# Delta rule: the squares of the convolved queries and keys on ScalarE instead of GpSimd

## The chip, the cores and the metric

The kernel runs on one core of one Trainium2 chip. The metric is the time of one execution in device microseconds (us); before the change the median of 3 runs is 2529.41 us (2528.31 to 2530.09). The engines are called TensorE (PE in the profile), VectorE (DVE), ScalarE (ACT), GpSimd (POOL) and SyncE (SP).

## What is computed

The reference is an encoder block: 512 tokens and 16 learned meta tokens in front, 1024 channels, a retention branch and a gated delta-rule branch side by side, merged by gates, and behind them an expert-retrieval layer. The change is in the delta-rule branch. Cut to what matters:

```python
qkv = silu(depthwise_conv(concat([q, k, v]), conv_w))   # 5 taps over the tokens
q, k, v = split(qkv)
q = l2norm(q.reshape(B, L, 8, 128)) * 128 ** -0.5        # x * rsqrt(sum(x*x) + 1e-6)
k = l2norm(k.reshape(B, L, 8, 128))
g = -exp(a_log) * softplus(a + dt_bias);  beta = sigmoid(bgate)
for d in (forward, backward):                            # per head: chunks, a triangular solve, a scan
    out += chunked_gated_delta(q, k, v, g[d], beta[d])
o = rms_norm(out, norm_g) * silu(z)
```

The squares that are moved are the x*x of the two l2norms, for one head 128 channels by 528 tokens each (of the queries' 16 meta tokens none is needed).

## The kernel before

The stage `delta_net` (line 1050) takes the eight heads one after another, channels on the 128 partitions and tokens along the free axis, all in float32 but for the projections. While a head is being solved and scanned, the next one is prepared. Each engine has its order written out by hand (`pe_order`, `act_order`, `dve_order` at lines 1128 to 1136): parts in capitals prepare the next head ("following"), parts in small letters work on this one. The function `run` first does the preparation of head 0 on its own (the opening), then a loop of seven turns, each with this head's parts and the preparation of the next, and at last the eighth head without preparation. Engines meet only at semaphores; each engine takes its instructions in order, so a wait holds up all that stands behind it.

The preparation of a head goes so. TensorE projects queries, keys and values (PROJ_Q, PROJ_K, PROJ_V; three bfloat16 products per pair, since a float32 weight is split into a rounded half and a rest). ScalarE copies each projection into `dn_conv_in` (lines 1420 and 1423). VectorE convolves: CONV_0 (queries), CONV_1 (keys) and CONV_2 (values) are each a scaling step (line 1630) and four multiply-and-add steps (line 1632), which read two tiles and follow one another by a semaphore. ScalarE applies Silu to the result (line 1433, SILU_0 to SILU_2), in place in `dn_conv_out`. GpSimd squares queries and keys (lines 1523, 1526, 1527) into `dn_squares`; TensorE sums the squares over the channels in SUMS (line 1275), which waits for `sq_ready`; ScalarE takes roots (LENGTHS, lines 1461 to 1466), VectorE makes reciprocals and diagonal matrices (SCALES), and TensorE spreads them.

The weights of the next head but one pass at the same time. SyncE loads a slice of 128x1024 float32, ScalarE writes the rounded half (`weights.hi`, line 209, the parts SPLIT_Q, SPLIT_K, SPLIT_V and split_z), and GpSimd the rest (`weights.lo`, line 214), which waits for the rounded half alone (`hi_done`). GpSimd has no order of parts: in each turn it does the products of this head (lines 1541 to 1554), the rest of the gate's weights, the squares of the next head, and then the rests of three slices (queries, keys, values), in this order.

This head's part in the same stretch is the solve: at each of seven levels TensorE multiplies (line 1300), VectorE masks the product into `dn_lx` (line 1686, `masks`), TensorE multiplies again (line 1312), VectorE subtracts (line 1697, `grow`), TensorE turns the result (line 1329) and ScalarE copies it back (line 1480, `turn`). In `dve_order` masks1 stands directly behind CONV_1, and the first three steps of CONV_2 (CONV_2.0 to CONV_2.2) stand ahead of masks2.

Of the kernel before, what the change touches and what calls it, by code (L numbers as in the profile page):

```python
# [18 lines left out]
ACT = mybir.ActivationFunctionType  # L19
# [9 lines left out]
META = 16  # L29
TOK = SEQ + META  # L30
# [99 lines left out]
def sbuf(nc, ctx, name, shape, dtype=F32):  # L130
    return ctx.enter_context(nc.sbuf_tensor(name, shape, dtype))
# [918 lines left out]
def delta_net(core, weights, a, hT, yT, ident, setup):  # L1050

    nc = core.nc
    NC5 = NT + 1
    with ExitStack() as ctx:
# [10 lines left out]
        cv = sbuf(nc, ctx, "dn_conv_out", [P, 3, TOK])  # L1065
        qk = sbuf(nc, ctx, "dn_q_k", [P, 2, TOK])
        expb = sbuf(nc, ctx, "dn_exp_b", [P, 2, SEQ])
        sq_meta = sbuf(nc, ctx, "dn_squares_meta", [P, META])
# [11 lines left out]
        sq = sbuf(nc, ctx, "dn_squares", [P, 2, NT, P])  # L1080
# [18 lines left out]
        s = {n: core.sem("dn_" + n) for n in names}  # L1099
# [53 lines left out]
        def out(name):  # L1153
            return core.banks[(early if name in early.place else bk).bank(name)]
# [5 lines left out]
        def by_chunk(ap):  # L1160
            return ap.rearrange("p (c n) -> p c n", c=NT)

        def over_chunks(ap):
            return ap.unsqueeze(1).broadcast_to([ap.shape[0], NT, ap.shape[-1]])
# [17 lines left out]
        with nc.Block() as block:  # L1182
            @block.sync
            def _(sp):
                sp.dma_start(masks[:, :, :, :], a["masks"]).then_inc(s["tables_in"], 16)
                sp.dma_start(norm_g[:, :], a["dn_norm_g"]).then_inc(s["tables_in"], 16)

                with sp.Fori(0, DH) as h:
                    for g in range(4):
                        weights.load(sp, h * 4 + (4 + g), g, True)  # L1190
# [223 lines left out]
            def _(act):  # L1414
                def following(part, hn, at_start):
                    if part in ("PROJ_Q", "PROJ_K", "PROJ_V"):
                        name = part[-1].lower()
                        i = "qkv".index(name)
                        early.wait_full(act, name, hn)
                        early.reads(name, nc.scalar.activation(pre[:, i, 2:2 + HALF], out(name)[:, 0:HALF],  # L1420
                                                               ACT.Copy))
                        early.wait_full(act, f"pm{i}", hn)
                        early.reads(f"pm{i}", nc.scalar.activation(pre[:, i, 2 + HALF:2 + TOK],  # L1423
                                                                   out(f"pm{i}")[:, 0:HALF], ACT.Copy))
                    elif part.startswith("SPLIT"):

                        i = "QKV".index(part[-1])
                        early.wait_full(act, f"pm{i}", hn)
                        weights.hi(act, 4 * hn + (4 + i), i, 0)
                    elif part.startswith("SILU"):  # L1430
                        i = int(part[-1])
                        act.wait_ge(s["conv_ready"], 3 * hn + (i + 1))
                        nc.scalar.activation(cv[:, i, :], cv[:, i, :], ACT.Silu).then_inc(s["silu_ready"], 1)
                    elif part == "EXP_B":

                        if not at_start:

                            act.wait_ge(s["qd_ready"], 2 * hn)
                        for i, d in enumerate(DIRS):
                            early.wait_full(act, "b" + d, hn)  # L1440
                            nc.scalar.activation(expb[:, i, :], out("b" + d)[:, :], ACT.Exp)\
                                .then_inc(s["expb_ready"], 1)
                    elif part == "EXP_DECAY":
                        for name in ("bf", "bb", "bm"):
                            early.wait_read(act, name, hn)
                        nc.scalar.activation(dec[:, :, :, :], dec[:, :, :, :], ACT.Exp)\
                            .then_inc(s["dec_ready"], 1)
                        nc.scalar.activation(decm[:, :], decm[:, :], ACT.Exp).then_inc(s["dec_ready"], 1)
                    elif part == "UNIT_COPY":
                        for name, dst in (("tk", k_tok), ("tv", v_tok)):  # L1450
                            bk.wait_full(act, name, hn)
                            bk.reads(name, nc.scalar.activation(dst[:, 0:NT, :], by_chunk(out(name)[:, :]),
                                                                ACT.Copy))
                        bk.wait_full(act, "tm", hn)
                        nc.scalar.activation(v_tok[0:META, NT, :], out("tm")[0:META, 0:P], ACT.Copy)
                        bk.reads("tm", nc.scalar.activation(k_tok[0:META, NT, :], out("tm")[0:META, P:2 * P],
                                                            ACT.Copy))
                    elif part == "LENGTHS":

                        early.wait_full(act, "ss", hn)  # L1460
                        nc.scalar.activation(inv_len[:, 0:NT], out("ss")[:, 0:NT], ACT.Sqrt, bias=eps[:, 0:1],
                                             scale=float(DK))
                        nc.scalar.activation(inv_len[0:META, 2 * NC5 - 1:2 * NC5],
                                             out("ss")[0:META, 2 * NC5 - 1:2 * NC5], ACT.Sqrt,
                                             bias=eps[0:META, 1:2])
                        early.reads("ss", nc.scalar.activation(
                            inv_len[:, NC5:NC5 + NT], out("ss")[:, NC5:NC5 + NT], ACT.Sqrt, bias=eps[:, 1:2]))
# [50 lines left out]

            @block.gpsimd
            def _(pool):  # L1520
                def squares(hn):
                    pool.wait_ge(s["silu_ready"], 3 * hn + 1)
                    nc.gpsimd.tensor_tensor(sq[:, 0, :, :], by_chunk(cv[:, 0, META:TOK]),
                                            by_chunk(cv[:, 0, META:TOK]), ALU.mult).then_inc(s["sq_ready"], 1)
                    pool.wait_ge(s["silu_ready"], 3 * hn + 2)
                    nc.gpsimd.tensor_tensor(sq_meta[:, :], cv[:, 1, 0:META], cv[:, 1, 0:META], ALU.mult)
                    nc.gpsimd.tensor_tensor(sq[:, 1, :, :], by_chunk(cv[:, 1, META:TOK]),
                                            by_chunk(cv[:, 1, META:TOK]), ALU.mult).then_inc(s["sq_ready"], 1)

                weights.lo(pool, 4, 0, 0)  # L1530
                squares(0)
                for g in range(1, 3):
                    weights.lo(pool, 4 + g, g, 0)
                pool.wait_ge(s["tables_in"], 32)

                def turn(h, more):

                    pool.wait_ge(s["expb_ready"], 2 * h + 2)
                    early.wait_read(pool, "nq", h)
                    for i in range(2):  # L1540
                        nc.gpsimd.tensor_tensor(qd[:, i, :], expb[:, i, :], qk[:, 0, META:TOK], ALU.mult)\  # L1541
                            .then_inc(s["qd_ready"], 1)

                    early.wait_read(pool, "kk", h)
                    bk.wait_read(pool, "kkm", h)
                    for i in range(2):
                        nc.gpsimd.tensor_tensor(lp[:, i, :, :], lt[:, i, :, :], over_chunks(masks[:, i, 0, :]),
                                                ALU.mult).then_inc(s["paired_ready"], 1)
                    nc.gpsimd.tensor_tensor(lpm[:, :], ltm[0:META, 0:META], masks[0:META, 0, 0, 0:META],
                                            ALU.mult).then_inc(s["paired_ready"], 1)  # L1550

                    bk.wait_read(pool, "qk", h)
                    for i, keep in enumerate((upper, lower)):
                        nc.gpsimd.tensor_tensor(attn[:, i, :, :], attn[:, i, :, :],
                                                over_chunks(keep[:, :]), ALU.mult).then_inc(s["attn_ready"], 1)

                    weights.lo(pool, h * 4 + 7, 3, 0)
                    if more:
                        squares(h + 1)
                        for g in range(3):  # L1560
                            weights.lo(pool, h * 4 + (8 + g), g, 0)

                with pool.Fori(0, DH - 1) as h:
                    turn(h, True)
                turn(DH - 1, False)

            @block.vector
# [1436 lines left out]
```

## Time and profile before

| what | value |
| --- | --- |
| median of 3 runs | 2529.41 us |
| the profiled execution | 2528.02 us, span 2526.2 us, mean granted clock 0.987 |
| TensorE busy | 2390.7 us (95%) |
| VectorE busy | 1714.8 us (68%) |
| ScalarE busy | 1007.9 us (40%) |
| GpSimd busy | 940.7 us (37%) |
| the delta rule | about 528 to 1176 us of the span |
| squares on GpSimd, 8 of each | 1.35, 0.21 and 1.04 us |
| one table load on ScalarE | 1.28 us; in a loop head one for each of Silu, Exp and Sqrt |

The busy shares are means over stages with different limits; what counts in the delta rule is read from its own stretch. A row of the timeline has the start, the duration, the engine, the line, the operation with out<-in, the shapes and the count of instructions that were merged, and in brackets the idle time of the engine ahead of it with what ended it. Several instructions that follow one another are merged into one row, whose duration is that of all; the rows of single instructions come from the same view over narrow windows.

### The profile page before, as it was taken

How to read it: one execution, taken by the hardware profiler on the slowest of the kernel's cores; microseconds unless marked ns; L12 is line 12 of the kernel's file. 1: busy time of each engine (PE TensorE's matmuls, PEld its weight loads, DVE VectorE, ACT ScalarE, POOL GpSimd, SP SyncE). 2: the span in 40 equal slices, each digit the busy share in tenths (PEclk: the TensorE clock that was granted, in tenths of full speed). 3: DMA queues.
4: the chain of work that ended last, by engine and by line, in shares of the span. 5: the costliest groups of instructions: out<-in, count | busy, mean ns of one | idle time of the engine just before them, and what ended most of it. 6: DMA issues, size and time to landing. Idle time of an engine off the chain costs nothing. (4 is left out here: it accounts for less than half of the span.)

```text
span 2526.2 us, 44777 instructions
## 1 busy us (share of the span) xinstructions
PE 2390.7 (95%) x14900; PEld 1447.1 (57%) x14993; DVE 1714.8 (68%) x3600; ACT 1007.9 (40%) x1759; POOL 940.7 (37%) x612
## 2 busy tenths in 40 slices
PE   7999998979999999988999999998999999999998
PEld 6444444448878888875465555554666544444443
DVE  7535422037777778763260778887999689999887
ACT  4422332223333334322222344334999634443331
POOL 4321331313221212311522467876777432222220
PEclk9999999999999999999999999999999999999999
DMA  5321322221110011002323388887999699999994
GB/s 207 103 67 33 100 67 73 67 73 35 34 32 9 25 33 33 8 0 67 100 84 117 126 263 274 290 277 242 350 390 405 212 368 388 388 389 374 361 352 155
DMA packets 174318, 440.40 MB, mean 174 GB/s; under 512 B 17408, under 2 KB 83584, under 8 KB 174096
## 3 DMA queue, kind: packets, MB, share of 16 engines
q1 hardware_dynamic: 132752, 288.20, 32.7%
q0 software_dynamic: 36864, 134.23, 15.4%
q10 hardware_dynamic: 4608, 16.78, 1.6%
q8 instruction: 50, 0.82, 0.1%
q14 instruction: 44, 0.36, 0.0%
HBM read 395.11 MB, written 44.04 MB: 174 GB/s over the span
## 5 line engine op out<-in xcount | busy, mean ns | idle before, releaser
L2045 POOL TENSOR_TENSOR hid_u_lo<-hid_u,hid_u_hi 128x1024 bf16<-128x1024 f32 x128 | 287.8, 2249 | 183.2 <-ACT hid_u_hi L2029 177.6
L150 PE MATMUL bank<-hT_hi,hid_u_hi 128*128 128x384 bf16 x1024 | 335.5, 328 | 20.0 <-POOL hid_u_lo L2045 11.2
L150 PE MATMUL bank<-hT_lo,hid_u_hi 128*128 128x384 bf16 x1024 | 335.5, 328 | 0.0
L150 PE MATMUL bank<-hT_hi,hid_u_lo 128*128 128x384 bf16 x1024 | 335.5, 328 | 0.0
L214 POOL TENSOR_TENSOR w_shared_lo<-w_raw,w_shared_hi 128x1024 bf16<-128x1024 f32 x72 | 158.0, 2210 | 393.6 <-ACT w_shared_hi L209 393.6
L150 PE MATMUL bank<-hT_hi,w_shared_hi 128*128 128x264 bf16 (+2 forms) x699 | 200.8, 295 | 7.6 <-ACT dn_conv_in L1423 4.5
L150 PE MATMUL bank<-hT_lo,w_shared_hi 128*128 128x264 bf16 (+2 forms) x699 | 200.7, 295 | 1.4 <-ACT ex_grid L2223 1.2
L150 PE MATMUL bank<-hT_hi,w_shared_lo 128*128 128x264 bf16 (+2 forms) x699 | 200.6, 295 | 0.3
L150 PEld LDWEIGHTS bank<-hT_hi,hid_u_hi 128*128 128x128 bf16 x1024 | 100.4, 98 | 99.4 <-issue 29.6
L2736 PE MATMUL bank<-w_shared_lo,ex_gated_hi 128*128 128x512 bf16 x384 | 146.2, 381 | 5.7 <-DVE ex_gated_lo L2818 4.9
L2736 PE MATMUL bank<-ex_v_hi,ex_gated_hi 128*128 128x512 bf16 x384 | 145.5, 379 | 1.4 <-DVE ex_gated_lo L2818 1.4
L2736 PE MATMUL bank<-ex_v_hi,ex_gated_lo 128*128 128x512 bf16 x384 | 145.5, 379 | 0.8
L2037 ACT ACTIVATE hid_gelu<-bank 128x384 f32<-128x384 f32 x128 | 62.0, 484 | 211.2 <-PE bank L150 211.0
L2736 PE MATMUL bank<-w_shared_hi,ex_gated_hi 128*128 128x512 bf16 x368 | 140.0, 380 | 0.8
L2736 PE MATMUL bank<-w_shared_hi,ex_gated_lo 128*128 128x512 bf16 x368 | 140.0, 380 | 0.0
L2736 PE MATMUL bank<-ex_v_lo,ex_gated_hi 128*128 128x512 bf16 x368 | 139.5, 379 | 0.0
L150 PEld LDWEIGHTS bank<-hT_hi,hid_u_lo 128*128 128x128 bf16 x1024 | 100.5, 98 | 67.1 <-issue 1.4
L2480 DVE TENSOR_TENSOR w_shared_lo<-spread_numbers,spread_keys_of 128x512 bf16<-128x512 bf16 x192 | 135.8, 746 | 3.2 <-DVE row_dots L2115 2.8
L214 POOL TENSOR_TENSOR ret_w_lo<-w_raw,ret_w_hi 128x1024 bf16<-128x1024 f32 x48 | 102.8, 2169 | 94.4 <-ACT ret_w_hi L209 94.4
L1541 POOL TENSOR_TENSOR dn_q_decayed<-dn_exp_b,dn_q_k 128x512 f32<-128x512 f32 x16 | 20.0, 1268 | 314.7 <-DVE dn_q_k L1578 314.7
L150 PEld LDWEIGHTS bank<-hT_lo,hid_u_hi 128*128 128x128 bf16 x1024 | 100.5, 98 | 60.0 <-issue 1.7
L2029 ACT ACTIVATE hid_u_hi<-hid_u 128x1024 bf16<-128x1024 f32 x128 | 133.9, 1047 | 0.4 <-DMA hid_u<-in_peer_u 0.4
(511 smaller groups left out, 5867.0 us busy)
## 6 DMA issues: line engine op xcount, KB each, us to landing
hid_u<-in_peer_u SPq DMA_DIRECT2D x128, 512.0 KB, 5.1
ex_v<-in_peer_v SPq DMA_DIRECT2D x128, 512.0 KB, 7.5
w_raw<-in_w_ret SPq DMA_DIRECT2D x60, 512.0 KB, 4.4
expert_hidden<-hid_gelu SPq DMA_DIRECT2D x128, 192.0 KB, 4.2
ex_gated<-expert_hidden SPq DMA_DIRECT2D x128, 192.0 KB, 5.0
w_raw<-in_w_dn SPq DMA_DIRECT2D x32, 512.0 KB, 3.5
expert_weights<-ex_grid ACTq DMA_DIRECT2D x32, 512.0 KB, 6.5
ex_weights<-expert_weights SPq DMA_DIRECT2D x64, 256.0 KB, 6.1
```

Source lines behind the costliest of these rows:

```text
L150: last = nc.tensor.matmul(out, left[l], right[r], start=start and i == 0, stop=stop and i == len(PASSES) - 1)
L214: self.nc.gpsimd.tensor_tensor(self.pairs[slot][1][:, m % 4, :, :], self.raw[:, m % self.RING, :, :], self.pairs[slot][0][:, m % 4, :, :], ...
L1541: nc.gpsimd.tensor_tensor(qd[:, i, :], expb[:, i, :], qk[:, 0, META:TOK], ALU.mult)\
L2029: self.nc.scalar.activation(self.us[0][:, m % 2, :, :], self.u32[:, m % RING, :, :], ACT.Copy).then_inc(self.u_hi, 1)
L2037: self.nc.scalar.activation(self.act_out[:, m % RING, :], self.core.banks[4 + m % 2][:, 0:DENSE], ACT.Gelu).then_inc(self.gelu, 1)
L2045: self.nc.gpsimd.tensor_tensor(self.us[1][:, m % 2, :, :], self.u32[:, m % RING, :, :], self.us[0][:, m % 2, :, :], ALU.subtract).then_inc ...
L2480: nc.vector.tensor_tensor(by_key(dst[:, u, :, :]), by_key(numbers[:, :].unsqueeze(1).broadcast_to([P, G, NK])), alike(keys_of[:, key, :, : ...
L2736: last = nc.tensor.matmul(core.banks[u][:, :], gs[l][:, slot, t * P:(t + 1) * P], vs[r][slot][:, half * 512:(half + 1) * 512], start=False ...
```

## The change

Each Silu of the queries and of the keys on ScalarE is followed by a wait for its own result and by the function Square into the same tiles as before; for the keys also the 16 meta columns. The last instruction of each raises `sq_ready`, as GpSimd's did. GpSimd's three products go, and with them its waits for `silu_ready`, in the opening and in the loop. ScalarE's order of parts is as it was.

```diff
                         act.wait_ge(s["conv_ready"], 3 * hn + (i + 1))
                         nc.scalar.activation(cv[:, i, :], cv[:, i, :], ACT.Silu).then_inc(s["silu_ready"], 1)
+                        if i < 2:
+                            act.wait_ge(s["silu_ready"], 3 * hn + (i + 1))
+                            if i:
+                                nc.scalar.activation(sq_meta[:, :], cv[:, 1, 0:META], ACT.Square)
+                            nc.scalar.activation(sq[:, i, :, :], by_chunk(cv[:, i, META:TOK]), ACT.Square)\
+                                .then_inc(s["sq_ready"], 1)
...
             def _(pool):
-                def squares(hn):
-                    pool.wait_ge(s["silu_ready"], 3 * hn + 1)
-                    nc.gpsimd.tensor_tensor(sq[:, 0, :, :], by_chunk(cv[:, 0, META:TOK]),
-                                            by_chunk(cv[:, 0, META:TOK]), ALU.mult).then_inc(s["sq_ready"], 1)
-                    pool.wait_ge(s["silu_ready"], 3 * hn + 2)
-                    nc.gpsimd.tensor_tensor(sq_meta[:, :], cv[:, 1, 0:META], cv[:, 1, 0:META], ALU.mult)
-                    nc.gpsimd.tensor_tensor(sq[:, 1, :, :], by_chunk(cv[:, 1, META:TOK]),
-                                            by_chunk(cv[:, 1, META:TOK]), ALU.mult).then_inc(s["sq_ready"], 1)
-
                 weights.lo(pool, 4, 0, 0)
-                squares(0)
                 for g in range(1, 3):
                     weights.lo(pool, 4 + g, g, 0)
...
                     weights.lo(pool, h * 4 + 7, 3, 0)
                     if more:
-                        squares(h + 1)
                         for g in range(3):
                             weights.lo(pool, h * 4 + (8 + g), g, 0)
```

## Rows read from the trace of the kernel before

**Rows 1.** Busy time by window: us, PE, PEld, DVE, ACT, POOL; clock, DMA.
```profile
666.00:742.00 76.00, 72.22 (x559) 61.88 (x561) 57.80 (x127) 27.45 (x54) 18.76 (x15) 1.00 0.09 28
742.00:818.00 76.00, 72.22 (x547) 62.21 (x548) 56.43 (x125) 26.28 (x53) 18.67 (x14) 0.98 0.09 28
```
**Rows 2.** Timeline of GpSimd: three heads' first square, one weight split.
```profile
665.57 1.35 POOL L1523 TENSOR_TENSOR dn_squares<-dn_conv_out 128x512 f32<-128x512 f32 x1 [4.59 <-ACT dn_conv_out L1433]
...
676.61 2.19 POOL L214 TENSOR_TENSOR w_shared_lo<-w_raw,w_shared_hi 128x1024 bf16<-128x1024 f32 x1 [1.17 <-ACT w_shared_hi L209]
...
741.74 1.35 POOL L1523 TENSOR_TENSOR dn_squares<-dn_conv_out 128x512 f32<-128x512 f32 x1 [4.59 <-ACT dn_conv_out L1433]
...
819.32 1.35 POOL L1523 TENSOR_TENSOR dn_squares<-dn_conv_out 128x512 f32<-128x512 f32 x1 [4.59 <-ACT dn_conv_out L1433]
```
**Rows 3.** Timeline of VectorE, 664 to 678 us.
```profile
664.73 0.49 DVE L1630 TENSOR_SCALAR dn_conv_out<-dn_conv_in,dn_conv_head 128x528 f32<-128x528 f32 x1
665.25 3.84 DVE L1632 SCALAR_TENSOR_TENSOR dn_conv_out<-dn_conv_in,dn_conv_head,dn_conv_out 128x528 f32<-128x528 f32 x4
669.01 1.28 DVE L1686 TENSOR_TENSOR dn_lx<-bank,dn_masks 128x512 f32<-128x512 f32 x2
...
672.59 0.86 DVE L1630 TENSOR_SCALAR dn_conv_out<-dn_conv_in,dn_conv_head 128x528 f32<-128x528 f32 x1
...
676.94 1.29 DVE L1686 TENSOR_TENSOR dn_lx<-bank,dn_masks 128x512 f32<-128x512 f32 x2
```
**Rows 4.** Timeline over narrow windows: single convolution steps and weight splits.
```profile
664.04 0.77 DVE L1632 SCALAR_TENSOR_TENSOR dn_conv_out<-dn_conv_in,dn_conv_head,dn_conv_out 128x528 f32<-128x528 f32 x1
...
673.48 2.53 DVE L1632 SCALAR_TENSOR_TENSOR dn_conv_out<-dn_conv_in,dn_conv_head,dn_conv_out 128x528 f32<-128x528 f32 x1
...
671.02 2.13 POOL L214 TENSOR_TENSOR w_shared_lo<-w_raw,w_shared_hi 128x1024 bf16<-128x1024 f32 x1
...
673.11 2.33 POOL L214 TENSOR_TENSOR w_shared_lo<-w_raw,w_shared_hi 128x1024 bf16<-128x1024 f32 x1
```
**Rows 5.** Timeline of ScalarE: queries' rounded half, a copy, values' half, a square.
```profile
662.79 1.04 ACT L209 ACTIVATE w_shared_hi<-w_raw 128x1024 bf16<-128x1024 f32 x1
...
674.46 1.09 ACT L1480 ACTIVATE dn_x<-bank 128x512 f32<-128x512 f32 x2 [4.68 <-PE bank L1329]
...
675.49 1.04 ACT L209 ACTIVATE w_shared_hi<-w_raw 128x1024 bf16<-128x1024 f32 x1
...
719.98 0.60 ACT L1506 ACTIVATE dn_g_tri<-bank 128x512 f32<-128x512 f32 x1 [3.52 <-PE bank L1383]
```
**Rows 6.** Timeline of TensorE, 669 to 682 us, and of VectorE at 682.
```profile
669.84 2.02 PE L1312 MATMUL bank<-dn_xt,dn_lx 128*128 128x128 f32 x16 [0.26 <-DVE dn_lx L1686]
...
675.20 2.02 PE L1300 MATMUL bank<-dn_x,dn_l 128*128 128x128 f32 x16 [0.23 <-ACT dn_x L1480]
...
681.24 1.98 PE L1300 MATMUL bank<-dn_x,dn_l 128*128 128x128 f32 x16
...
682.36 0.69 DVE L1686 TENSOR_TENSOR dn_lx<-bank,dn_masks 128x512 f32<-128x512 f32 x1 [0.29 <-PE bank L1300]
```
**Rows 7.** Timeline of the opening: GpSimd's two squares, TensorE's longest wait.
```profile
543.79 1.50 POOL L1523 TENSOR_TENSOR dn_squares<-dn_conv_out 128x512 f32<-128x512 f32 x1
...
547.59 1.04 POOL L1527 TENSOR_TENSOR dn_squares<-dn_conv_out 128x512 f32<-128x512 f32 x1
...
560.35 0.63 PE L150 MATMUL wide<-hT_lo,w_shared_hi 128*128 128x512 bf16 x1 [8.32 <-ACT dn_inverse_lengths L1466]
```
**Rows 8.** Timeline of VectorE and GpSimd, 729 to 732 us.
```profile
729.18 2.76 DVE L1757 TENSOR_TENSOR dn_yT_lo<-dn_gate_z,dn_yT_hi 128x512 f32 x1 [0.92 <-ACT dn_yT_hi L1513]
...
730.14 1.25 POOL L1554 TENSOR_TENSOR dn_attn<-dn_attn,dn_lower 128x512 f32<-128x512 f32 x1
```
**Rows 9.** Timeline of TensorE at 389 us, and the window behind it.
```profile
389.05 0.66 PE L573 MATMUL bank<-ident,merged 128*128 128x128 f32 x4 [3.22 <-DVE merged L740]
...
390.00:395.00 5.00, 3.35 (x12) 2.15 (x12) 4.93 (x8) 1.99 (x4) 0.00 (x0) 0.50 0.00 0
```

## The prediction

> **What bounds the kernel now.** First the windows by head [rows 1]. The delta rule does its eight heads one after another between 528 and 1176 us. In a head TensorE is busy 72.2 of 76 us, VectorE 57.8, ScalarE 27.4, GpSimd 18.8. So no engine here is simply too slow, and what counts is which instruction TensorE's queue, taken in order, waits for. GpSimd is busy for a quarter of the time; relieving it gives nothing by itself. Then the timeline of GpSimd [rows 2], VectorE [rows 3] and ScalarE [rows 5] over the stretch in which the next head is convolved, and TensorE over the same stretch [rows 6]. The reader is to see a chain: the last step of CONV_1 on VectorE ends at 665.25 + 3.84 = 669.09 and VectorE goes straight on to the level-1 mask product (669.01, no idle time in its row), for which TensorE waits 0.26 us (669.84). In this place VectorE sets the end. Last, single instructions [rows 4]: a convolution step takes 0.77 us at 664.04 but 2.53 us at 673.48, where GpSimd's weight split (673.11 to 675.44) runs beside it. The step ends at 676.01, 0.57 after the split: it stood until the split was over. The scaling step at 672.59 takes 0.86 [rows 3] instead of 0.49, ending 0.30 after the split that began at 671.02. The two engines exclude each other when both read two tiles of on-chip memory; the mask products, which read one operand from a bank, do not stand still (676.94, 1.29 us for two beside the split of 676.61, against 1.28 for the two of 669.01).
>
> **What goes from GpSimd.** Three products per head, the first 1.35 us [rows 2]. That one held up CONV_1: four steps take 4 x 0.77 + 3 x 0.03 = 3.18 alone and took 3.84, so its going is worth 0.66 us of VectorE.
>
> **What comes to ScalarE.** Per head two squares of 128x512 and one of 16 columns. The trace has no square out of on-chip memory there; the nearest is the same function from a bank, 0.60 [rows 5]. Its row has no table load ahead, though a square root was the function before it. Whether the square needs a load beside Silu no row shows: between nothing and one 1.28 us load at each change of function (the table of the profile has that duration). I take nothing. In a loop head the room behind the second Silu is the 4.68 us in which ScalarE waits for TensorE before the copy of 674.46; 0.60 + 0.60 + a little fits, and the first square fits likewise ahead of the copies of the values' projection. Both squares are read only by SUMS, 16 us later. Cost in the loop: nothing; without that cover it would be the 1.3 us.
>
> **What moves.** Here lies the price. In GpSimd's program the weight splits of the next queries and keys stood behind the squares, and the squares behind Silu. So these splits began at 671.02, after CONV_1. With the squares gone, they wait only for ScalarE's rounded half. That of the queries ends at 662.79 + 1.04 = 663.83 [rows 5]; a split begins 0.08 later (675.49 + 1.04 against 676.61 [rows 2, 5]), so at 663.91, in the middle of CONV_0. Step by step:
> - Query split 663.91 to 666.04 (2.13, [rows 4]). The last step of CONV_0, due at 664.04, stands till then and ends 0.57 later, at 666.61 instead of 664.81: +1.80.
> - Key split: next in the queue. In the opening, GpSimd's square behind a split took 1.50 (543.79; the other one, with nothing beside it, took 1.04 at 547.59), so it let the standing convolution step go first and lost 0.46 [rows 7]. So the key split ends at 666.00 + 2.13 + 0.46 = 668.59.
> - CONV_1's scaling step, due at 666.53, stands and ends 0.30 after it, at 668.89. Its four steps follow undisturbed: 668.92 + 3.18 = 672.10 instead of 669.09: **+3.01**.
> - Given back: CONV_2's first three steps lose their disturbance. They begin 3.01 later, at 675.60, and need 0.49 + 2 x 0.77 + 0.06 = 2.09, so end at 677.7. The level-2 mask product needs TensorE's product, 1.12 after that begins (681.24 to 682.36 [rows 6]); it could have begun at 675.20 + 1.12 = 676.32 and began at 676.94, so 0.62 was VectorE's lateness. With all else 3.01 later it begins at 679.33, when VectorE is free. Net **+2.39 per head**. Behind it TensorE and VectorE alternate as before, so nothing more comes back.
>
> Seven heads are prepared in the loop: 7 x 2.39 = 16.7. In the first of them the rounding lies 0.18 later against the steps; then the convolution step gets in first and the query split stands, with the same two splits ahead of CONV_1's end.
>
> A rule against this change stands in the Trainium skill, "SBUF — State Buffer", section "Who interferes with whom": of a VectorE instruction with two on-chip inputs and a GpSimd instruction that reads there, the later one is blocked for the other's whole instruction. The trace shows more once: VectorE's product of 729.18 stood for 2.76 us, past the next GpSimd product too (730.14 to 731.39) [rows 8]. By the rule CONV_1 is 3.01 late; by that row the last step of CONV_0 stands through both splits, to 668.13 + 0.57 = 668.70, and CONV_1 ends at 672.43, 3.34 late, which makes 7 x 2.72 = 19.0.
>
> **The opening.** Before the loop the first head's preparation is exposed: TensorE waits 8.32 us for ScalarE's lengths (560.35 [rows 7]), and ScalarE's second Silu, the copies and the exponentials are the way to it. The key square, with the 16 columns, now stands ahead of these copies: 0.8 (0.60 + some 0.2, an estimate). The key split comes where the query square stood (543.79) and held up a step of CONV_1 by 0.66, as in the loop: if the split gets ahead of the last step, 2.13 - 1.04 = +1.1; if not, the 0.66 is saved. So +0.1 to +1.9; table loads would add up to 2 x 1.28. I take +1.9, as the key split would be ready about 0.1 ahead of that step.
>
> **The clock.** TensorE's wait at 669.84 grows from 0.26 to 3.3 us. The granted clock fell to its lower level, 1.2 GHz, behind one wait of that size: after 3.22 us at 389.05, the window from 390 to 395 has 0.50 [rows 9]. In a head without a fall the loop takes 76.17 (665.57 to 741.74), in one with a short fall (0.98 [rows 1]) 77.58: a fall costs 1.41 [rows 2]. Three of the seven loop heads have one now (one row stands for the three). None left would be -4.2, one in every head +5.6. I take two more: +2.8.
>
> **Sum.** 16.7 + 1.9 + 2.8 = +21.4. The profiled execution took 2528.02 (span 2526.2, so 1.8 lie around it); it becomes 2549.4. The median of the runs is 1.39 above the profiled one (0.05%), so 2550.8: **2551 us**, +0.85%.
>
> **Rivals.**
> (a) *VectorE keeps its place.* If a GpSimd split finds no gap between convolution steps (they follow one another within 0.03 us), both splits slip behind CONV_1, about where they are now. Then only the square's 0.66 goes, of which TensorE sees the 0.26 of its wait: 7 x -0.26 = -1.8; with the opening's +0.1 to +0.8 the time is 2528, and 2524 if the three falls of the clock go. It turns on one point: who has the port at 663.9. Against it: the square of 665.57 came between two steps of CONV_1 [rows 2, 3].
> (b) *The clock falls in every head and stays down longer*, as behind 389.05. Taken as three short falls each (an estimate): 7 x 3 x 1.41 = 29.6 instead of the three now (4.2), so 16.7 + 1.9 + 25.4 = +44: 2573. A rule of the Trainium skill speaks for it ("TensorE: Matmul & The Clock Gate", "Why this matters for your kernels": no gaps between bursts of matmuls, or the clock goes back). By that rule, each head's 3.3 us wait counts; [rows 9] agree for one wait. Against it: in the heads TensorE is busy up to that wait and from its end on.
> (c) *More is given back than 0.62*: TensorE's waits for VectorE later in the head take up the delay, 1 us left per head: 7 + 1.9, 2538. Against it: they are 0.2 to 0.4 us each and their works depend on each other.
>
> **How the numbers follow.** Forecast 0.70 (2542 to 2557: 16.7 to 19.0, 0.1 to 1.9, -4.2 to +5.6, trimmed a little), (a) 0.12, (b) 0.10, (c) 0.08. No change means within 0.2%, about 5 us, which is what a measurement of this kernel can tell. Faster: a third of (a), 0.04; same: the rest of (a) and a little, 0.09; slower 0.87. The range 2536 to 2564 leaves out (a) and the far part of (b), about 0.2.
>
> **What would show it.** In the profile after: GpSimd's splits of queries and keys begin 0.1 us behind ScalarE's rounding, near the end of CONV_0; one convolution step of CONV_0 and the scaling step of CONV_1 take 2 us and more, those of CONV_2 at their 0.49 and 0.77; TensorE's wait for the level-1 mask product 3.3 us in every loop head; heads of 78.5 us or more, about 80 with a fall. No new table loads. It is wrong if the splits still begin behind CONV_1, or if VectorE's steps beside them stay at 0.77 us.

## The result

The changed kernel takes 2559.9 us (median of 4 runs, 2558.95 to 2564.96) against 2529.28 us for the kernel before (median of 4 runs): 30.6 us more, ratio 1.0126 with a 95% interval of 1.0114 to 1.0139. The profiled execution took 2559.6 us with a span of 2557.8 us, 31.6 us above the span of before.

The waits of TensorE between 560 and 1110 us in the changed kernel (us in total, times, longest):

```profile
PE bank L1312 <- DVE dn_lx L1681: 23.1, 7, 3.3
PE wide L150 <- ACT dn_inverse_lengths L1472: 7.9, 1, 7.9
PE bank L1329 <- DVE dn_xt L1692: 6.8, 26, 0.3
```

The first row was a wait of 0.26 us per head before [rows 6]; now it is 3.3 us in each of the seven loop heads. Why, the timeline of VectorE in the changed kernel shows, over the stretch that answers to [rows 3]; the lines are the same operations, five lower in number:

```profile
668.04 0.47 DVE L1625 TENSOR_SCALAR dn_conv_out<-dn_conv_in,dn_conv_head 128x528 f32<-128x528 f32 x1
668.55 4.97 DVE L1627 SCALAR_TENSOR_TENSOR dn_conv_out<-dn_conv_in,dn_conv_head,dn_conv_out 128x528 f32<-128x528 f32 x4
673.45 2.36 DVE L1625 TENSOR_SCALAR dn_conv_out<-dn_conv_in,dn_conv_head 128x528 f32<-128x528 f32 x1
675.85 3.18 DVE L1627 SCALAR_TENSOR_TENSOR dn_conv_out<-dn_conv_in,dn_conv_head,dn_conv_out 128x528 f32<-128x528 f32 x4
678.95 1.28 DVE L1681 TENSOR_TENSOR dn_lx<-bank,dn_masks 128x512 f32<-128x512 f32 x2
...
684.25 0.48 DVE L1625 TENSOR_SCALAR dn_conv_out<-dn_conv_in,dn_conv_head 128x528 f32<-128x528 f32 x1
684.77 1.57 DVE L1627 SCALAR_TENSOR_TENSOR dn_conv_out<-dn_conv_in,dn_conv_head,dn_conv_out 128x528 f32<-128x528 f32 x2
```

and the timeline of GpSimd and ScalarE beside it:

```profile
670.83 4.69 POOL L214 TENSOR_TENSOR w_shared_lo<-w_raw,w_shared_hi 128x1024 bf16<-128x1024 f32 x2 [2.93 <-ACT w_shared_hi L209]
...
669.72 1.99 ACT L209 ACTIVATE w_shared_hi<-w_raw 128x1024 bf16<-128x1024 f32 x2
673.56 0.65 ACT L1433 ACTIVATE dn_conv_out<-dn_conv_out 128x528 f32<-128x528 f32 x1 [1.86 <-DVE dn_conv_out L1627]
674.24 0.63 ACT L1438 ACTIVATE dn_squares<-dn_conv_out 128x512 f32<-128x512 f32 x1
...
679.74 0.22 ACT L1437 ACTIVATE dn_squares_meta<-dn_conv_out 128x16 f32<-128x16 f32 x1
679.86 0.61 ACT L1438 ACTIVATE dn_squares<-dn_conv_out 128x512 f32<-128x512 f32 x1
687.25 1.08 ACT L1486 ACTIVATE dn_x<-bank 128x512 f32<-128x512 f32 x2 [6.78 <-PE bank L1329]
```

The two splits of queries and keys start at 670.83, while ScalarE is still rounding the keys, and stand beside CONV_0 and the start of CONV_1: the four steps of CONV_0 take 4.97 instead of 3.18 us, CONV_1's scaling step 2.36 instead of 0.49. CONV_2, which stood beside them before, is free (0.48 and 1.57). The squares themselves cost what was put down for them (0.63, 0.22, 0.61), without a table load, and lie in idle time of ScalarE.

The rest of the loss is in TensorE's clock. TensorE behind that wait in the changed kernel, and a window over most of its first three rows (columns as in [rows 1]):

```profile
679.78 3.75 PE L1312 MATMUL bank<-dn_xt,dn_lx 128*128 128x128 f32 x16 [3.27 <-DVE dn_lx L1681]
683.33 0.45 PE L1308 MATMUL wide<-dn_x_meta 128*128 128x16 f32 x2
683.61 3.00 PE L1264 MATMUL bank<-dn_g_tri,dn_ones 128*128 128x512 f32 x4
...
690.00 2.03 PE L1312 MATMUL bank<-dn_xt,dn_lx 128*128 128x128 f32 x16
```

```profile
679.80:685.20 5.40, 5.40 (x20) 4.63 (x21) 2.78 (x7) 0.68 (x2) 0.00 (x0) 0.50 0.00 0
```

The same sixteen matmuls took 2.02 us before [rows 6] and take 2.03 one level later (690.00); behind the wait they take 3.75, at a granted clock of 0.50, which is the lower level of 1.2 GHz. The windows of three heads of the changed kernel:

```profile
651.50:733.00 81.50, 75.27 (x564) 64.27 (x563) 58.95 (x127) 28.62 (x57) 16.64 (x12) 0.96 0.09 26
733.00:814.50 81.50, 75.23 (x564) 64.92 (x563) 59.02 (x127) 28.62 (x57) 16.83 (x12) 0.96 0.08 26
977.80:1058.10 80.30, 74.08 (x564) 63.62 (x563) 58.97 (x127) 28.62 (x57) 16.66 (x12) 0.98 0.08 26
```

Heads of 81.5 us with a mean granted clock of 0.96, one of 80.3 with 0.98, where before they were 76.17 at 1.00 and 77.58 at 0.98 [rows 1, 2].

### The profile page after: what moved, and what is told of

It is laid out like the page before. It is cut to its first block and busy times, and to the rows that moved or that the text cites. A ratio compares the mean times of both kernels' runs of the same rounds, so it can differ in the third digit from the quotient of the medians.

```text
span 2557.8 us, 44856 instructions
## 1 busy us (share of the span) xinstructions
PE 2409.3 (94%) x14993; PEld 1458.7 (57%) x14993; DVE 1724.4 (67%) x3600; ACT 1018.3 (40%) x1783; POOL 921.3 (36%) x588
## 5 line engine op out<-in xcount | busy, mean ns | idle before, releaser
L2731 PE MATMUL bank<-w_shared_hi,ex_gated_hi 128*128 128x512 bf16 x384 | 146.3, 381 | 3.8 <-DVE ex_gated_lo L2813 3.8
L2731 PE MATMUL bank<-w_shared_hi,ex_gated_lo 128*128 128x512 bf16 x384 | 146.0, 380 | 0.0
L2731 PE MATMUL bank<-ex_v_lo,ex_gated_hi 128*128 128x512 bf16 x384 | 145.5, 379 | 0.0
L2534 ACT ACTIVATE w_shared_hi<-w_shared_lo,spread_weight_low 128x128 bf16<-128x128 bf16 x384 | 121.5, 394 | 28.3 <-DVE w_shared_lo L2475 26.0
```

The source lines that it names most:

```text
L2534: ins = nc.scalar.activation(first[1][:, u, i, :], place[:, u, i, :], ACT.Copy, scale=weight_low[:, tokens(u * G + i)])
L2731: last = nc.tensor.matmul(core.banks[u][:, :], gs[l][:, slot, t * P:(t + 1) * P], vs[r][slot][:, half * 512:(half + 1) * 512], start=False ...
```

## The experiments

Three places are kept apart in what follows, each read from the profiled execution of the kernel. The opening is the stretch from GpSimd's first split of the delta rule to its first product of queries and decays (line 1541 before). The loop is the stretch from that product of the first head to that of the eighth, seven heads. The rest is all behind it. Before: 29.05, 535.40 and 1420.3 us; the changed kernel: 32.21, 566.32 and 1418.3. The rest lay between 1417.7 and 1423.1 in all the kernels that were profiled, though none touches it, and what lies ahead of the opening between 540.9 and 543.1, so medians that differ by 2 or 3 us say little by themselves and the stretches say more.

**The place of the splits, squares left on ScalarE.**

```diff
                     if more:
+                        pool.wait_ge(s["silu_ready"], 3 * (h + 1) + 2)
                         for g in range(3):
                             weights.lo(pool, h * 4 + (8 + g), g, 0)
```

> The changed kernel, with one wait more: in the loop GpSimd's weight splits of the next head wait for the Silu of the keys, which is where the squares held them before. Squares stay on ScalarE. Theory (the splits moved into CONV_0 and CONV_1 and stop VectorE there): the splits begin some 0.1 us after that Silu, CONV_0 and CONV_1 take 3.18 us for four steps again, TensorE's seven waits of 3.3 us for the level-1 mask product shrink under 0.3 us, the falls of the clock behind them go, and the time is 2524 to 2532 us (the opening keeps its +3). Rival (the squares cost ScalarE, or what ScalarE delays, the time): the waits stay and the time is 2555 to 2562.

Measured: 2523.73 us, just under the 2524 to 2532 expected, ratio 0.9966 (0.9953 to 0.9978) to the kernel before. The timeline of VectorE and GpSimd in this kernel:

```profile
665.69 3.18 DVE L1628 SCALAR_TENSOR_TENSOR dn_conv_out<-dn_conv_in,dn_conv_head,dn_conv_out 128x528 f32<-128x528 f32 x4
668.78 0.49 DVE L1626 TENSOR_SCALAR dn_conv_out<-dn_conv_in,dn_conv_head 128x528 f32<-128x528 f32 x1
669.31 3.18 DVE L1628 SCALAR_TENSOR_TENSOR dn_conv_out<-dn_conv_in,dn_conv_head,dn_conv_out 128x528 f32<-128x528 f32 x4
672.64 0.69 DVE L1682 TENSOR_TENSOR dn_lx<-bank,dn_masks 128x512 f32<-128x512 f32 x1 [0.15 <-PE bank L1300]
...
676.23 1.61 DVE L1626 TENSOR_SCALAR dn_conv_out<-dn_conv_in,dn_conv_head 128x528 f32<-128x528 f32 x1
...
673.33 4.22 POOL L214 TENSOR_TENSOR w_shared_lo<-w_raw,w_shared_hi 128x1024 bf16<-128x1024 f32 x2 [8.29 <-ACT dn_conv_out L1433]
```

One wait on GpSimd takes the whole loss of the loop away: both convolutions are undisturbed and VectorE now waits for TensorE at the mask product (0.15) instead of the reverse. The loop is 526.22 us, 75.21 a head, 0.96 under the kernel before where that has no fall of the clock. So the loss did not come from the squares on ScalarE. The loop's gain of 9.2 us over the kernel before has three parts: no square takes 0.66 us of VectorE in CONV_1; the splits, with no square ahead of them, begin 0.84 us behind the end of CONV_1 instead of 1.93, and so are sooner out of CONV_2's way; and the clock fell in three loop heads before and falls in one now, the first. The last group of experiments parts the first two.

**The same in the opening.**

```diff
                 weights.lo(pool, 4, 0, 0)
+                pool.wait_ge(s["silu_ready"], 2)
                 for g in range(1, 3):
                     weights.lo(pool, 4 + g, g, 0)
```

> As the first one, and in the opening too the splits of keys and values wait for the Silu of the keys. Theory: the opening's delay of some 3 us has two parts, the key split that stops a step of CONV_1 (about 1.1 us, and with the square's 0.66 gone up to 1.8) and the squares that stand ahead of ScalarE's copies (0.8 us); this kernel takes the first away, so 1 to 2 us under the first kernel: 2522 to 2531. Rival (the opening is late by the squares on ScalarE alone): the same time as the first kernel within 0.5 us.

Measured: 2518.51 us, below the 2522 to 2531 expected, ratio 0.9948 (0.9932 to 0.9965), the fastest of all. The opening is 29.04 us instead of 32.41 in the experiment ahead of it, so 3.4 us, more than the 1 to 2 expected; the other 2 us between the medians are of the size by which the rest varies. TensorE in the opening, first the changed kernel:

```profile
549.37 3.55 PE L1264 MATMUL bank<-dn_g_tri,dn_ones 128*128 128x512 f32 x4 [3.75 <-ACT dn_conv_in L1423]
```

then this experiment:

```profile
549.51 1.96 PE L1264 MATMUL bank<-dn_g_tri,dn_ones 128*128 128x512 f32 x4 [2.01 <-ACT dn_conv_in L1423]
```

The key split made the wait 1.74 us longer, and the matmuls behind the longer wait ran at the lower clock, 3.55 for 1.96 us. The squares that stand ahead of ScalarE's copies cost the opening nothing that is seen (29.04 against 29.05 before): their 0.8 us are paid by the 0.66 us which the square on GpSimd took from CONV_1 there.

**The order alone.** In the kernel before, with no work moved between engines:

```diff
                     if more:
+                        for g in range(2):
+                            weights.lo(pool, h * 4 + (8 + g), g, 0)
                         squares(h + 1)
-                        for g in range(3):
-                            weights.lo(pool, h * 4 + (8 + g), g, 0)
+                        weights.lo(pool, h * 4 + 10, 2, 0)
```

> The kernel before, squares on GpSimd, with one change of order in the loop: the splits of the next queries and keys stand ahead of the two squares instead of behind them. No work moves between engines. Theory (the order on GpSimd does it): CONV_0 and CONV_1 are stopped by the splits as in the changed kernel, and CONV_1 by the first square as well, 3.0 to 4.0 us of TensorE's waiting per head, with a fall of the clock behind it: 2555 to 2568 us. Rival (the squares on ScalarE do it): 2527 to 2532 us.

Measured: 2564.86 us, ratio 1.0128 (1.0111 to 1.0145). Its timeline of VectorE has the changed kernel's steps and one more stop, by the first square:

```profile
668.23 4.96 DVE L1633 SCALAR_TENSOR_TENSOR dn_conv_out<-dn_conv_in,dn_conv_head,dn_conv_out 128x528 f32<-128x528 f32 x4
673.11 2.36 DVE L1631 TENSOR_SCALAR dn_conv_out<-dn_conv_in,dn_conv_head 128x528 f32<-128x528 f32 x1
675.51 3.84 DVE L1633 SCALAR_TENSOR_TENSOR dn_conv_out<-dn_conv_in,dn_conv_head,dn_conv_out 128x528 f32<-128x528 f32 x4
```

and its row of TensorE's waits for the mask product:

```profile
PE bank L1312 <- DVE dn_lx L1687: 27.5, 7, 3.9
```

With the first experiment this settles it from both sides: the splits' place makes the loss with the squares on either engine.

**The clock.** In the changed kernel, TensorE's wait is filled with matmuls whose result nobody reads:

```diff
                             bk.fills(f"y{d}{level}", last)
+                        if level == 1 and not isinstance(h, int):
+                            early.wait_free(pe, "ss", h + 1)
+                            for _ in range(13):
+                                nc.tensor.matmul(out("ss")[:, 0:SEQ], hT[0][:, 0, 0:P],
+                                                 hT[0][:, 0, 0:SEQ], start=True, stop=True)
                         for d, i in parts:
                             bk.wait_read(pe, f"y{d}{level}", h)
```

> The changed kernel with 13 matmuls of 128x512 bfloat16 on TensorE in the loop heads, directly behind the level-1 product, ahead of the wait for VectorE's mask product; their result goes to a bank that is free then and is written over. They fill 2.8 of the 3.3 us in which TensorE waits; no other work is touched. Theory (of the +30 some 14 come from the clock, which falls behind each of these waits): no fall behind the wait, VectorE's and GpSimd's stretches as in the changed kernel, heads of 78.6 to 80.1 us instead of 81.5, time 2544 to 2552 us. Rival (the +30 is waiting and the clock is a bystander): 2558 to 2562 us.

Measured: 2546.74 us, ratio 1.0054 (1.0037 to 1.0071). VectorE stops as in the changed kernel:

```profile
670.44 4.97 DVE L1632 SCALAR_TENSOR_TENSOR dn_conv_out<-dn_conv_in,dn_conv_head,dn_conv_out 128x528 f32<-128x528 f32 x4
675.33 2.37 DVE L1630 TENSOR_SCALAR dn_conv_out<-dn_conv_in,dn_conv_head 128x528 f32<-128x528 f32 x1
```

TensorE does not (the added matmuls are line 1307, so line 1312 is now 1317):

```profile
678.45 2.75 PE L1307 MATMUL wide<-hT_hi 128*128 128x512 bf16 x12
681.66 2.02 PE L1317 MATMUL bank<-dn_xt,dn_lx 128*128 128x128 f32 x16 [0.46 <-DVE dn_lx L1686]
```

and its windows of two heads:

```profile
653.40:732.00 78.60, 74.98 (x572) 63.06 (x575) 58.91 (x127) 28.64 (x57) 16.62 (x12) 1.00 0.09 27
732.00:810.60 78.60, 74.98 (x572) 63.06 (x575) 58.91 (x127) 28.65 (x57) 16.62 (x12) 1.00 0.08 27
```

The mask product comes as late as in the changed kernel, but the sixteen matmuls behind it take 2.02 us again, and heads two to seven take 78.60 us each at a clock of 1.00. More work on TensorE made the kernel 13 us faster, and its loop 16.8 (549.56 us for 566.32). It also parts the two causes: a head without falls is 76.17 before and 78.60 here, so the stops of VectorE, less what the squares' going gives back, cost 2.43 us a head, 17.0 in seven. The loop of the changed kernel is 566.32; without falls it would be 74.07 + 2.43 (the first head, which had none before) + 6 x 78.60 = 548.1. Falls take 18.2 us of it, against 3 x 1.41 = 4.2 before. So of the loop's 30.9 us, 17.0 are stops and some 14 the clock.

The falls of the changed kernel stand in two places. Behind each of the seven waits there is one: the sixteen matmuls of line 1312 take 2.96 to 3.76 us there. Three of the heads, the third to the fifth, have another directly behind SUMS, and there the kernel before has its own three, with no long wait ahead. In the kernel before:

```profile
764.50 0.20 PE L1275 MATMUL wide<-dn_ones,dn_squares_meta 128*16 128x1 f32 x2
764.63 3.19 PE L1300 MATMUL bank<-dn_x,dn_l 128*128 128x128 f32 x16
```

and in the changed kernel:

```profile
780.62 0.20 PE L1275 MATMUL wide<-dn_ones,dn_squares_meta 128*16 128x1 f32 x2
780.75 3.33 PE L1300 MATMUL bank<-dn_x,dn_l 128*128 128x128 f32 x16
```

In a head without that fall these sixteen take 2.05 us. The three behind SUMS are thus not new, and the 14 us are those behind the waits, 2.0 us each (an estimate: 18.2 less 4.2, over seven).

**Splits behind all convolutions.** Three kernels, each with the loop's three splits held until the last step of CONV_2.

```diff
                     if more:
+                        pool.wait_ge(s["conv_ready"], 3 * (h + 1) + 3)
                         for g in range(3):
                             weights.lo(pool, h * 4 + (8 + g), g, 0)
```

The first has this alone on top of the changed kernel.

> The changed kernel, and in the loop GpSimd's three weight splits of the next head wait for the last step of CONV_2 (the values), so that they stand beside no convolution step at all; the opening is the changed kernel's. If a split beside CONV_2 still costs something in the first experiment, its heads get shorter than the 75.21 us measured there. By the give-back of the prediction (0.62 us, slack of VectorE up to the level-2 mask product) a split beside CONV_2 that ends by 674.1 is covered: heads of 75.2 to 75.3 us, time as in the first experiment within 3 us. Rival (any split beside the convolutions costs its stop): heads of 74.6 us or less, some 4 us faster.

Measured: 2523.09 us, ratio 0.9971 (0.9962 to 0.9981); loop 526.23 us and 75.20 to 75.22 a head, the opening 32.41. It is the first experiment's time and loop. So the stop of 1.1 us that a split still makes in CONV_2's scaling step (1.61 in place of 0.49 at 676.23 above) is covered.

The second also keeps the opening's squares on GpSimd, and with them the function `squares`.

```diff
-                        if i < 2:
+                        if i < 2 and not at_start:
...
                 weights.lo(pool, 4, 0, 0)
+                squares(0)
                 for g in range(1, 3):
```

> As the one before it in this group (splits behind CONV_2 in the loop, squares of the loop on ScalarE), but the opening has the squares on GpSimd, as the kernel before. Theory (the opening's delay comes from the squares ahead of ScalarE's copies and from the key split that stops CONV_1): the opening comes back to that of the kernel before, 2.6 to 3.2 us earlier than in the kernel of the line above, heads unchanged: 2517 to 2523 us. Rival (the opening's delay is hidden later): equal within 1 us.

Measured: 2521.29 us, ratio 0.9958 (0.9944 to 0.9973); opening 28.99 us, 3.4 less than in the kernel with the changed opening, loop 526.17. The delay of the opening isn't hidden by anything behind it. In the medians only 1.8 of the 3.4 us are seen; the rest of the program is 2.4 us longer in this profile.

The third is the kernel before with the same wait, its squares on GpSimd throughout.

> The kernel before, squares on GpSimd throughout, and in the loop the three splits wait for the last step of CONV_2. Against the line above it differs only in where the loop's squares are made. Theory (the square on GpSimd stops one step of CONV_1 for 0.66 us, of which TensorE sees 0.26 us or a little more): heads of 75.5 to 75.6 us where those above have 75.2, so 2 to 3 us more: 2521 to 2527 us; if a fall of the clock stays in some heads, 1.4 us each on top. Rival (taking the squares off GpSimd is worth nothing in the loop): equal to the line above within 1 us.

Measured: 2525.97 us, ratio 0.9986 (0.9975 to 0.9996). The first product of two following heads on GpSimd, in the second kernel of this group:

```profile
645.18 2.50 POOL L1547 TENSOR_TENSOR dn_q_decayed<-dn_exp_b,dn_q_k 128x512 f32<-128x512 f32 x2 [33.82 <-DVE dn_q_k L1584]
...
720.38 2.50 POOL L1547 TENSOR_TENSOR dn_q_decayed<-dn_exp_b,dn_q_k 128x512 f32<-128x512 f32 x2 [32.20 <-DVE dn_q_k L1584]
```

and in this one:

```profile
875.61 2.50 POOL L1541 TENSOR_TENSOR dn_q_decayed<-dn_exp_b,dn_q_k 128x512 f32<-128x512 f32 x2 [32.22 <-DVE dn_q_k L1579]
...
951.23 2.49 POOL L1541 TENSOR_TENSOR dn_q_decayed<-dn_exp_b,dn_q_k 128x512 f32<-128x512 f32 x2 [32.20 <-DVE dn_q_k L1579]
```

75.20 against 75.62: with the splits out of the way, moving the squares is worth 0.42 us a head, and two of the three falls that are left in this kernel's loop (heads of 77.02 and 77.09) go too; the one in the first head stands in both. The other 0.55 us up to the 76.17 of the kernel before are the place of the splits alone: TensorE's waits for the mask product of line 1312 go from 13 of together 4.5 us to 6 of 1.6. The loop is 526.17 against 531.74. So the change was sound in itself; it lost because the squares had also been holding back the splits.

## Why the prediction was right, and where its sizes were off

The direction and the mechanism of the delay held, and the time lies in the stated range; but 2559.9 is above the forecast's own stretch of 2542 to 2557, and 2551 was 9 us short. That it still lies in the range is owed to the range's width, up to 2564, and not to the sum. Step by step:

- *What goes and comes*: held. The squares take 0.63, 0.22 and 0.61 us, no load of a table stands ahead of them, and they lie in idle time (6.78 us are left ahead of the next copy).
- *What moves*: held to a hundredth. The last step of CONV_0 was put 1.80 us late; the four took 4.97 for 3.18, 1.79. CONV_1's scaling step was to take from 666.53 to 668.89, 2.36; it took 2.36. The key split was to lose 0.46 to the standing step: the two took 4.69, which is 2 x 2.13 + 0.43. By the Trainium skill's rule on the shared port ("SBUF — State Buffer", "Who interferes with whom") the earlier instruction blocks the later one for its length. Here these rows agree. The harsher reading of [rows 8], in which one step stands through both splits and CONV_1 is 3.34 late, did not come about.
- *What is given back*: held. 2.39 us a head were left over; the heads with the filled wait show 2.43, so 17.0 for 16.7 in seven.
- *The opening*: mis-sized. +1.9 was taken, +3.2 measured (32.21 for 29.05). The wait for ScalarE's copies grew by 1.85 us (1.90 before, 3.75 after), as put down; what was left out is that the clock falls behind it, 1.6 us on the matmuls of line 1264 (3.55 us for 1.96), of which the wait for the lengths, 7.9 us for 8.32, gave back 0.4.
- *The clock*: this is the step that failed. Two falls more than before, +2.8, were taken; the runs show +14. [rows 9] had the clock lower behind a wait of 3.22 us, and the new waits were worked out as 3.3; the rows spoke for a fall in every head and the sum took fewer. In the changed kernel the clock falls behind each of the seven waits (3.27 to 3.34 us), and the three falls behind SUMS stay as they were before. So seven falls were new and not two, and they cost 2.0 us each and not 1.41; in two heads, the second and the seventh, a fall costs 2.7 to 2.9. Even the +5.6 that the prediction gave for a fall in every head was short, as it let the new falls stand in place of the old three. Rival (b) had the mechanism, and its three short falls a head were too many. The rule put beside it, of the Trainium skill's "TensorE: Matmul & The Clock Gate" ("Why this matters for your kernels"), is that gaps between bursts of matmuls bring the clock back down. All seven waits agree with it.
- *What lies behind the loop* took 2 us less, as it varies.

Rival (a), that VectorE keeps its place, fell with the first row of GpSimd: the query split got in at 670.83, between two steps of CONV_0. Rival (c) fell with the 2.43 us.

Not settled: in which heads the clock falls behind SUMS. It does so in three heads before and in three of the changed kernel, and in the first head alone with the wait filled or with the splits held back and the squares on ScalarE; what decides it was not tried. Nor was it tried whether a split that reads nothing from on-chip memory would stop VectorE.

## What to carry to other kernels

Work taken off an engine lets what stood behind it in that queue start sooner; ask where that then falls, above all on GpSimd, whose weight splits and VectorE's convolution steps shut each other out here. Here one wait that puts the loop's splits back behind the convolutions turns +1.3% into -0.3%, and a second one in the opening makes it -0.5%. The waits of TensorE that grew to 3.3 us cost more than their length: price the clock for each occurrence, and if such a wait can't go, try matmuls without a use in it, which here were cheaper than idle time.

## What the runs showed of the hardware

- With a VectorE step of two on-chip inputs standing, GpSimd's next product let it pass between two splits (two splits in 4.69 us, each 2.13 alone), yet in [rows 8] one stood through a second product. Which of the two happens was not found.
- Thirteen matmuls more per head on TensorE, put into a wait of 3.3 us, gave back 13 us in all (16.8 in the loop), by the clock alone.
- The granted clock fell to its lower level behind seven waits of 3.27 to 3.34 us and one of 3.75, and not behind the 1.90 and 2.01 us in the openings of the kernel before and of the second experiment. It fell too behind SUMS in some heads, with TensorE busy up to it and through it (764.50 and 764.63 above).
- Square on ScalarE behind Silu and behind a square root needs no load of a table: the loads in the delta rule are 27, as many as before.
